# Seven packed transfers, a halved third panel, and weights converted four and three units ahead

### What does this kernel compute?

```python
h = rmsnorm(x, g_pre[l])
proj = h @ w_in[l]
(a_u, a_v, a_z, b_a, b_b, b_z, c_x, c_z, d_b, d_c, d_x, d_z, gate_logits) = jnp.split(proj, SPLITS, axis=-1)
v_n = layernorm(a_v, ln_v_g[l], ln_v_b[l])
out_a = gmlp_spatial(a_u, v_n, w_s[l], b_s[l]) * jax.nn.silu(a_z)
glu = b_a * jax.nn.sigmoid(b_b)
...
gates = jax.nn.sigmoid(gate_logits + b_gate[l]).reshape(bsz, t, N_BRANCH, D_MODEL)
merged = gates[:, :, 0] * (out_a @ w_branch[l, 0])
merged = merged + gates[:, :, 1] * (out_b @ w_branch[l, 1])
...
y = merged @ w_out[l]
x = x + rmsnorm(y, g_post[l])
```

### Which lines change?

The first transfers become seven instead of five: six of the eight slices travel alone, and slices 4 and 5 as a pair. The third panel's transfer, its conversion and its wait are halved at 512 columns. The filling matmuls at the start go from 11 to 9, and the sum of the squares of x is placed one slice later in the fourth panel. ScalarE converts the weights of unit u + 4 (before: u + 5) in step u, and VectorE those of u + 3 (before: u + 4).

```diff
--- before.py
+++ after.py
@@ -81,7 +81,7 @@
 EARLY = 8
 SCALED = 6
 
-R_AT, RB_AT = (3, 2), (4, 0)
+R_AT, RB_AT = (3, 3), (4, 0)
 
 
 FIRST = {"CX": OWN - PH - PH % 2, "DC": OWN - SH, "DX": OWN - SH}
@@ -179,7 +179,7 @@
 
 
 SLOTS = 7
-HI_AHEAD, LO_AHEAD = 5, 4
+HI_AHEAD, LO_AHEAD = 4, 3
 
 READY = 9
 
@@ -209,7 +209,7 @@
 BY_POOL = [n for n, (_, by_pool) in enumerate(Y_PARTS) if by_pool]
 SCALED_BY = {0: 1, 2: 2, 3: 3, 6: 3}
 BY_ACT = (1, 3, 5)
-FIRST_PARTS = [(0, 1), (1, 2), (2, 4), (4, 6), (6, 8)]
+FIRST_PARTS = [(0, 1), (1, 2), (2, 3), (3, 4), (4, 6), (6, 7), (7, 8)]
 
 
 def build(nc, first_t, w_all, cols, bs_rows, mask_t, lnv_rows, ws_t, pool_w, y_t, states_out, v_s):
@@ -321,6 +321,7 @@
     cols_loaded, const_loaded, consts_set = sem("cols_loaded"), sem("const_loaded"), sem("consts_set")
     w_landed = [sem(f"w_landed{s}") for s in range(SLOTS)]
     first_hi_done, first_lo_done = sem("first_hi_done"), sem("first_lo_done")
+    third_landed, third_hi_done, third_lo_done = sem("third_landed"), sem("third_hi_done"), sem("third_lo_done")
     w_hi_done, w_lo_done = sem("w_hi_done"), sem("w_lo_done")
     acc_done, side_done = sem("acc_done"), sem("side_done")
     acc_free = [sem(f"acc_free{b}") for b in range(BANKS)]
@@ -404,7 +405,9 @@
         for n, part_ in enumerate(FIRST_PARTS):
             k = slice(*part_)
             sp.dma_start(xa[:, k, :], first_t[:, k, :]).then_inc(first_landed[n], 16)
-        load(HALVED)
+        third = w_raw[HALVED]
+        sp.dma_start(third[:, 0:WB], w_all[0, :, 0:WB]).then_inc(third_landed, 16)
+        sp.dma_start(third[:, WB:DM], w_all[0, :, WB:DM]).then_inc(w_landed[HALVED], 16)
         load(HALVED + 1)
         sp.dma_start(col[:, :], cols).then_inc(cols_loaded, 16)
         for u in range(HALVED + 2, READY):
@@ -576,7 +579,11 @@
         act.activation(sig[:, 0, 0:1], ones[:, 0:1], ACT.Sigmoid)
         for n in range(len(FIRST_PARTS)):
             first_high(n)
-        high(2)
+        third = slice(0, WB), slice(WB, DM)
+        act.wait_ge(third_landed, 16)
+        act.activation(w_hi[HALVED][:, third[0]], w_raw[HALVED][:, third[0]], ACT.Copy).then_inc(third_hi_done, 1)
+        act.wait_ge(w_landed[HALVED], 16)
+        act.activation(w_hi[HALVED][:, third[1]], w_raw[HALVED][:, third[1]], ACT.Copy).then_inc(w_hi_done, 1)
         high(3)
         square(0)
         square(1)
@@ -793,7 +800,13 @@
 
         for n in range(len(FIRST_PARTS)):
             first_low(n)
-        low(2)
+        def low_third(n, done):
+            dve.tensor_tensor(w_lo[HALVED][:, n], w_raw[HALVED][:, n], f(w_hi[HALVED])[:, n], ALU.subtract).then_inc(done, 1)
+
+        dve.wait_ge(third_hi_done, 1)
+        low_third(slice(0, WB), third_lo_done)
+        dve.wait_ge(w_hi_done, 1)
+        low_third(slice(WB, DM), w_lo_done)
         low(3)
         dve.wait_ge(squared, 1)
         add_squares(0, 2, 2)
@@ -1152,7 +1165,7 @@
         LATE = 6
         FILL = {1: 1, 2: 1}
         pe.wait_ge(consts_set, 1)
-        keep_clock(11)
+        keep_clock(9)
         for n, part_ in enumerate(FIRST_PARTS):
             keep_clock(FILL.get(n, 0))
             for u in range(HALVED):
@@ -1171,7 +1184,9 @@
             if u == SCALE_AT:
                 spread("VB", "VAR", W)
 
-            if u >= HALVED and u != AT["O", 0, 1]:
+            if u == HALVED:
+                pe.wait_ge(third_lo_done, 1)
+            elif u > HALVED and u != AT["O", 0, 1]:
                 pe.wait_ge(w_lo_done, u - HALVED + 1)
             if u < HALVED:
                 continue
@@ -1201,6 +1216,8 @@
                     panel((name, ph, i), s, 0, KT, mg_hi, mg_lo, 0, W, before)
             elif u < EARLY:
                 def before(k):
+                    if (u, k) == (HALVED, CT):
+                        pe.wait_ge(w_lo_done, 1)
                     if (u, k) == R_AT:
                         all_squares()
                     if (u, k) == RB_AT:
```

### What does the profiler show before the change?

The page is one execution under the profiler, slowest core; times in us unless marked ns, Lnnn a source line. Parts: engine busy times, 40 slices in busy tenths (PEclk is TensorE's granted clock), DMA queues, the critical chain, the costliest instruction groups (busy, mean ns, idle before and its releaser), DMA issues.

```text
span 342.2 us, 6805 instructions; the slowest of 8 cores (339.7 to 342.2 us)
## 1 busy us (share of the span) xinstructions
PE 328.1 (96%) x2572; PEld 321.8 (94%) x2572; DVE 269.4 (79%) x399; ACT 203.5 (59%) x359; POOL 117.1 (34%) x122
## 2 busy tenths in 40 slices
PE   7699999999999999999999999999999999899990
PEld 7699879999999999999999999999999999899990
DVE  2779998689987987689999999988887558696534
ACT  3766465345544777757766788678864566453210
POOL 0013223624425999805357693000000103254003
PEclk9899999999999999999999999999999999999996
DMA  7999975545445666555555565655665655453003
GB/s 165 309 309 243 291 211 165 182 152 179 125 144 165 194 189 186 187 180 188 175 178 174 182 197 188 176 182 185 184 184 178 189 163 182 148 183 125 2 0 126
DMA packets 17663, 60.46 MB, mean 177 GB/s; under 512 B 1952, under 2 KB 3232, under 8 KB 17632
## 3 DMA queue, kind: packets, MB, share of 16 engines
q1 hardware_dynamic: 17200, 59.64, 56.9%
q10 hardware_dynamic: 432, 0.41, 0.4%
HBM read 58.63 MB, written 1.40 MB: 175 GB/s over the span
## 4 chain that ended last, share of the span: by engine, by line
PE 91%; DMA 4%; DVE 2%; POOL 1%; ACT 0%; issue 0%; DVEq 0%; SPq 0%; ACTq 0%
PE acc L1096 84%; PE acc L1114 3%; DMA xa<-in_first_t 2%; DMA w_raw<-in_w_all 1%; PE acc L1077 1%; PE acc L1128 1%; PE acc L1132 1%; PE acc L1059 0%; POOL out_lo L455 0%; PE acc L1066 0%; ACT w_hi L533 0%; DVE yg L1007 0%; DVE xg_lo L785 0%; DVE xa L1011 0%; POOL r_col L441 0%
## 5 line engine op out<-in xcount | busy, mean ns | idle before, releaser
L1096 PE MATMUL acc<-h_hi,w_hi 128*128 128x264 f32 (+2 forms) x544 | 155.3, 286 | 0.0
L1096 PE MATMUL acc<-h_lo,w_hi 128*128 128x264 f32 (+2 forms) x544 | 154.0, 283 | 0.0
L1096 PE MATMUL acc<-h_hi,w_lo 128*128 128x264 f32 (+2 forms) x544 | 153.5, 282 | 0.0
L672 DVE TENSOR_TENSOR w_lo<-w_raw,w_hi 128x1024 fp32r<-128x1024 f32 x102 | 130.4, 1284 | 11.9 <-ACT w_hi L533 4.1
L533 ACT ACTIVATE w_hi<-w_raw 128x1024 fp32r<-128x1024 f32 x102 | 107.4, 1055 | 49.9 <-DMA w_raw<-in_w_all 48.5
L1096 PEld LDWEIGHTS acc<-h_hi,w_hi 128*128 128x128 f32 x544 | 102.0, 187 | 0.4
L1096 PEld LDWEIGHTS acc<-h_lo,w_hi 128*128 128x128 f32 x544 | 102.1, 188 | 0.1
L1096 PEld LDWEIGHTS acc<-h_hi,w_lo 128*128 128x128 f32 x544 | 102.1, 188 | 0.0
L561 ACT ACTIVATE xa<-glu,col 128x200 f32<-128x200 f32 x120 | 45.4, 450 | 1.3
L455 POOL TENSOR_TENSOR out_lo<-res,out_hi 128x264 fp32r<-128x264 f32 x16 | 19.3, 1208 | 61.1 <-ACT out_hi L550 61.1
L441 POOL TENSOR_TENSOR r_col<-r_in,nhalf 88x3 f32<-88x3 f32 (+1 forms) x3 | 2.7, 908 | 106.6 <-DVEq L685 85.8
(11 more groups left out here) (144 smaller groups left out, 438.5 us busy)
## 6 DMA issues: line engine op xcount, KB each, us to landing
w_raw<-in_w_all SPq DMA_DIRECT2D x102, 512.0 KB, 4.1
xa<-in_first_t SPq DMA_DIRECT2D x3, 577.0 KB, 9.1
ws<-in_ws_t SPq DMA_DIRECT2D x1, 912.0 KB, 8.6
xa<-in_first_t SPq DMA_DIRECT2D x2, 288.5 KB, 3.5
bsx<-in_bs_rows SPq DMA_DIRECT2D x1, 528.0 KB, 8.5
lnv<-in_lnv_rows SPq DMA_DIRECT2D x1, 512.0 KB, 14.4
out_y_t<-xa SPq DMA_DIRECT2D x3, 132.0 KB, 2.6
out_y_t<-xa ACTq DMA_DIRECT2D x3, 132.0 KB, 2.5
```

What stands on the lines that cost most here:

```text
L672: dve.tensor_tensor(w_lo[s][:, :], w_raw[s][:, :], f(w_hi[s]), ALU.subtract).then_inc(w_lo_done, 1)
L1096: ins = pe.matmul(bank(key, n), wt[s][:, wk], part[:, k, c0:c0 + n], start=(k == 0 and m == 0), stop=(k == nk - 1 and m == 2))
```

### What were the times without the change?

| | before |
|---|---|
| median of 3 runs | 343.01 us (342.84 to 344.08) |
| the profiled execution: time, span of its slowest core | 343.97 us, 342.2 us |
| spans of the 8 cores | 339.7 to 342.2 us |
| TensorE matmuls (PE) busy | 328.1 us (96%) |
| VectorE (DVE), ScalarE (ACT), GpSimd (POOL) busy | 269.4, 203.5, 117.1 us |
| mean granted TensorE clock of the slowest core | 0.987 |

### Did it help?

Change in run time: +0.70%.

Over nine runs of each, the changed kernel took 346.1 us (median) against 343.5 us: the ratio is 1.0070, with a 95% interval of 1.0053 to 1.0086, which is 1.8 to 3.0 us slower. In the profiled execution the spans of the cores are 342.1 to 343.9 us, on the mean of the eight 2.0 us longer than before. The slowest core is now core 1; before it was core 3.

What follows compares the result with a forecast made beforehand. TensorE, busy 96% of the span, bounds the kernel, so only its few idle stretches and what paces VectorE could matter. 343.0 - 0.2 (opening) + 1.0 (later weights) gave about 343.7 us, range 341.2 to 346.2.

Steps and rivals of the forecast that it cites:

- Later conversions starve TensorE at two places: Weights one unit later: VectorE's conversions of units 9 and 17 end too late for TensorE, 0.5 us lost at each.
- The second place: Unit 17: VectorE's conversion at 69.05 is ready at 70.3, TensorE wants it at 69.76; another 0.5 us lost.
- The squares start at 17.18 as before: Opening, ScalarE: the squares of x follow the fourth panel's conversion, whose transfer has the same bytes ahead, so start unchanged.
- the gate: Before the values: sums, root, diagonal and VectorE's first scalings follow the squares in line, and TensorE needs both.
- A saving of TensorE in the opening is taken back at the gates: First two panels' matmuls end about a microsecond sooner, but TensorE only meets the gates earlier; gain 0.41 us at most.
- Later stages should have room enough: Stages after unit 17's conversion: the later weight conversions should cost TensorE nothing more; no loss entered in the sum.
- The strongest other side: Scaling chain runs a microsecond or two ahead, opening's whole gap kept: about 341 us; faster by over 0.5% had 0.16.
- The likeliest case: Whole kernel: time within 0.5% of before, chance 0.56.
- the opening's sign: Opening, up to the values: forecast as a gain, 0.41 us at most, say 0.2 us.

### Why the prediction had the direction right and the size too small

The main cause of the slowdown is the shorter look-ahead, by which ScalarE and VectorE convert each weight panel (a unit) one step later than before. With it alone the kernel took 344.55 us against 343.47 (0.9 to 2.0 us slower), and TensorE loses 0.85 us in the values (units 8 to 11) and 0.8 us in units 16 to 18 on the mean of the cores. The opening alone (seven first transfers, halved third panel, fewer filling matmuls, a later sum of squares) took 343.66 against 343.47 (0 to 1.1 us slower). The two differences, 1.1 and 0.2 us by the medians and 1.4 and 0.55 us by the ratios, leave some of the measured 2.6 us (1.8 to 3.0) unassigned. The mean span of the eight cores, over the runs at the full clock, scatters less than the slowest core's time: 340.20 us before, 342.07 with the look-ahead alone and 340.72 with the opening alone, so 1.87 and 0.52 us, together 2.4. What is left lies within the interval.

- **Later conversions starve TensorE at two places: right, but mis-sized.** The prediction expected VectorE's half of unit 9 and of unit 17 to be ready 0.5 us too late each. The traces show both places. The values' stage, which unit 9 is in, grew from 14.70 to 15.55 us. The term missed ScalarE: the high part of unit 9 is also made one step later, behind a sigmoid that waits 1.40 us for VectorE. When VectorE's look-ahead was put back to four, with ScalarE's left at four, VectorE waited 1.46 us for that high part, and on the two cores whose clock had been full since 20 us the values still took 15.5 us. The second place is three units long instead of one: units 16, 17 and 18 each start 0.05 to 0.08 us after their conversion ends, and lose 0.78 us together. The sum of the two terms was 1.0 us predicted and 1.63 us measured.
- **"The squares start at 17.18 as before": failed.** By this step the opening was to gain 0.2 us. The bytes in front of the fourth panel were the same, but it landed later: over five profiles with each opening, at 15.80 us with the old and 16.24 with the new one, and the squares of x, behind its conversion, start at 16.79 and 17.23. The chain from the squares to the scaling, which the prediction had rightly named as the gate, has a shortest time: from the squares' start to the values' start 22.40 us or more pass on every core of the profiled executions at the full clock, of all four kernels, and less than 22.5 on most. So it starts 0.44 us later and ends later: the values started 0.50 us later in the changed kernel, and the 0.41 us that TensorE idled ahead of them are still there on seven of eight cores. It was wrong to take a transfer's landing from the bytes alone. About half of the delay (12.92 to 13.13 us) is there when the last piece of x lands, ahead of the halved panel. The fourth panel is also issued later, behind three more issues (at 6.06 us instead of 3.80, on the mean). Whether the pieces, the halved panel or the later issue delay it was not run apart. The Trainium skill's page "Perfetto Trace Analysis" (DMA Optimizations) says that splitting transfers can help when the DMA engines are generally idle. Here they were not: their busy share was 0.95 from 10 to 20 us on the slowest core before the change.
- **A saving of TensorE in the opening is taken back at the gates: right, and there was little to take back.** Seven transfers were to end the first two panels about a microsecond sooner. The last of their 48 matmuls starts 0.43 us sooner on the mean of the cores (17.09 for 17.52 us), and the waits for these slices sum up to 3.06 us after and 3.05 before. Six of eight cores then wait for the sum of the squares, up to 1.2 us, though it is taken a slice later; before, one did.
- **"Later stages should have room enough": half right.** From the second pooling product to the last branch product, 218 us, no time is lost or gained on any core. At the last branch product, however, 0.85 us came back on the mean: on the slowest core ScalarE had waited 1.46 us for a transfer with the branch's high part queued behind it, and with a shorter look-ahead does not. The output panels lost 0.53 us of this again. Neither was in the sum; together they lower it by 0.3 us in these two executions. The 0.85 us are not all the look-ahead's: with the opening alone, and the old look-ahead, 0.67 us came back there, too, as the transfer kept TensorE waiting on only one core. The four losses with the look-ahead alone (0.85, 0.2, 0.6 and 0.5 us) sum up to about 2.2 us, and its mean span grew by 1.87: an estimate of its usual gain there is the difference, 0.3 us.
- **The strongest other side** was that both engines, held up less by early conversions, run the scaling chain ahead. They do no such thing: with the look-ahead alone, too, no core starts the values sooner than 22.40 us after its squares, and these start from a transfer. What a shorter look-ahead gives back sat 250 us later.

The predicted 343.7 us had the direction, and the 346.1 us lies inside the range given, by 0.1 us. That it does owes something to luck, as two terms that were not in the sum partly cancel. The likeliest case, a difference within 0.5%, did not come (it was 0.7%), mostly by the opening's sign and by the two places' sizes.

### What carries over to other kernels?

A look-ahead has two ends: too far, and an engine stands in front of a transfer with urgent work queued behind it; too near, and the consumer catches up at the one stage where the producer is held by something else. Its price is read there, by setting each conversion's new end against the consumer's start, for every engine of the chain and not only the last. Where an engine paces another through a wait, splitting transfers helps only if the transfer that starts the pacing chain doesn't land later; look at that one, not at the first pieces.

### What did the runs show of the hardware?

A stretch at TensorE's lower clock cost most where it came late in the opening. In the four profiled executions at the full clock (before, changed, and each half of the change alone; eight cores each), a core's granted clock from 8 us up to the values is 1.00 throughout or falls once. Where it doesn't fall, on 15 cores, the values start 22.4 to 22.5 us after the squares. Where it falls at 9.0 to 12.5 us, on 11 cores, they start up to 0.6 us later than that, and on six of these no later; where it falls at 13.0 us or behind, on six cores, 0.2 to 1.1 us later. The latest is the changed kernel's slowest core: TensorE waited 1.23 us at the sum of the squares, from 24.7 to 28 us its matmuls ran at 0.45 us instead of 0.30, and the granted clock of the stretch from 20 to 30 us is 0.83 (window in us; busy us of PE, PEld, DVE, ACT and POOL, with counts; the clock; DMA share; GB/s):

```profile
10.00:20.00 10.00, 8.43 (x60) 7.95 (x59) 7.45 (x13) 7.59 (x13) 0.00 (x0) 1.00 0.98 314
20.00:30.00 10.00, 8.77 (x55) 8.14 (x54) 7.42 (x13) 5.88 (x8) 1.02 (x1) 0.83 0.82 265
30.00:40.00 10.00, 10.00 (x75) 10.00 (x75) 9.86 (x16) 4.13 (x10) 5.07 (x4) 1.00 0.84 272
```

The part below 1.00 lies at the lower of the two levels, 1.2 GHz. It fell on the product with the diagonal, which took 1.27 us instead of the 0.70 of the slowest core before, and VectorE waited 0.49 us for it. So this core starts the values 1.28 us later than the slowest core before, of which only 0.68 us come from the squares. On the slowest core before, the clock was low from 12.5 to 15.9 us, its matmuls took 0.45 us there, too, and the values start 22.41 us after the squares. That the wait of 1.23 us brought the fall is not shown: on three other cores (one of the changed kernel, two with the opening alone) TensorE waited 1.05 to 1.13 us at the same place, and the clock stayed at 1.00 behind it.

VectorE's subtraction of a 128x1024 panel takes 1.21 to 1.23 us in all 392 places of the changed kernel's profile where GpSimd is idle, and 1.59 to 1.61 us in all 24 where GpSimd subtracts a merged operand (`mg_lo`) throughout; beside GpSimd's other work, or beside GpSimd for a part of its time, it takes 1.22 to 2.16 us. The Trainium skill's page "GPSIMD Engine Reference" (Specifications) states that GpSimd shares its memory interfaces with VectorE, with contention for VectorE's instructions of two operands in memory; the 24 places agree.
